# Two-layer decoder trunk: the last stage's gather ring packed, dense tiles of two keys in one 4 KB run per partition, six buffers

**Profile.** The page is one execution under the profiler, slowest core; times in us unless marked ns, Lnnn a source line. Parts: engine busy times, 40 slices in busy tenths (PEclk is TensorE's granted clock), DMA queues, the critical chain, the costliest instruction groups (busy, mean ns, idle before and its releaser), DMA issues.

```text
span 3207.7 us, 22526 instructions
## 1 busy us (share of the span) xinstructions
PE 2058.5 (64%) x6761; PEld 1085.1 (34%) x6761; DVE 2306.9 (72%) x2923; ACT 618.5 (19%) x1768; POOL 1749.0 (55%) x1045
## 2 busy tenths in 40 slices
PE   8997697553677652646377763566676330397996
PEld 4957243221222321323122232332333320262642
DVE  1219955677777679666977479867887999886675
ACT  1110121000111101110011112110124980240600
POOL 0204543256666547534766556644567888765383
PEclk9998999877899986779699987788898555699999
DMA  9679999999999999999999999999999999999897
GB/s 332 249 263 406 420 420 420 421 420 421 422 422 421 413 420 413 421 410 422 419 421 421 421 410 413 421 421 418 399 416 419 422 421 422 416 388 408 320 398 300
DMA packets 234262, 1285.53 MB, mean 401 GB/s; under 512 B 25569, under 2 KB 25633, under 8 KB 122017
## 3 DMA queue, kind: packets, MB, share of 16 engines
q0 software_dynamic: 147728, 1007.75, 76.3%
q1 hardware_dynamic: 86416, 276.38, 22.1%
HBM read 1281.94 MB, written 2.10 MB: 400 GB/s over the span
## 4 chain that ended last, share of the span: by engine, by line
DMA 28%; issue 24%; POOL 22%; PE 19%; DVE 5%; ACT 1%; POOLq 0%; DVEq 0%; SPq 0%; PEldq 0%; ACTq 0%
POOL ring L634 22%; DMA ring<-in_peer_v,eidx 10%; DMA ring<-in_peer_u,eidx 8%; PE ps L1231 5%; DMA ring<-in_peer_v_tiles 4%; PE ps L1258 3%; PE ps L1031 3%; PE ps L1015 3%; DVE X L1759 2%; DMA HT<-in_peer_wq 2%; DMA PR<-in_w_in 2%; PE ps L1249 2%; PE ps L1168 2%; DMA kdup<-in_peer_v_tiles 1%; DMA ring<-in_w_in 1%
## 5 line engine op out<-in xcount | busy, mean ns | idle before, releaser
L1749 DVE CUSTOM_DVE_ANT_0 kdup<-ring,H 128x2048 bf16<-128x2048 f32 x512 | 1173.3, 2292 | 312.4 <-DMA ring<-in_peer_u,eidx 299.7
L634 POOL DMA_INDIRECT ring<-in_peer_u,eidx x512 | 920.9, 1799 | 793.2 <-DVE dots L1749 597.0
L634 POOL DMA_INDIRECT ring<-in_peer_v,eidx x512 | 804.9, 1572 | 476.4 <-DVE X L1759 151.7
L1759 DVE SCALAR_TENSOR_TENSOR X<-ring,wgt,X 128x1024 f32<-128x1024 f32 (+3 forms) x384 | 516.5, 1345 | 205.2 <-DMA ring<-in_peer_v,eidx 193.9
L1231 PE MATMUL ps<-ring,KT 128*128 128x512 f32 (+1 forms) x1024 | 440.7, 554 | 199.7 <-DMA ring<-in_peer_v,eidx 157.4
L1231 PEld LDWEIGHTS ps<-ring,KT 128*128 128x128 f32 x1024 | 177.6, 193 | 439.7 <-issue 324.8
L1759 DVE SCALAR_TENSOR_TENSOR X<-ring,gate,X 128x1536 f32<-128x1536 f32 (+1 forms) x127 | 205.1, 1615 | 55.6 <-DMA ring<-in_peer_v,eidx 54.8
L1231 PE MATMUL ps<-ring,A 128*128 128x512 f32 x416 | 203.3, 611 | 64.2 <-ACT A L761 33.8
L1249 PE MATMUL ps<-gain 128*128 128x64 f32 (+1 forms) x768 | 130.9, 326 | 114.6 <-ACT gain L780 114.6
L761 ACT ACTIVATE KT<-ident,wgt 128x128 f32<-128x128 f32 x224 | 89.2, 402 | 452.3 <-PE ps L1231 452.2
L1249 PEld LDWEIGHTS ps<-gain 128*128 128x128 f32 x768 | 124.3, 237 | 127.8 <-ACT gain L780 124.5
(11 more groups left out here) (385 smaller groups left out, 2528.6 us busy)
## 6 DMA issues: line engine op xcount, KB each, us to landing
ring<-in_w_in SPq DMA_DIRECT2D x17, 2048.0 KB, 12.8
PR<-in_peer_wq SPq DMA_DIRECT2D x30, 1024.0 KB, 16.1
PR<-in_w_out SPq DMA_DIRECT2D x24, 1024.0 KB, 13.5
ring<-in_peer_v_tiles SPq DMA_DIRECT2D x88, 256.0 KB, 19.1
PR<-in_w_in SPq DMA_DIRECT2D x24, 768.0 KB, 14.5
ring<-in_w_out SPq DMA_DIRECT2D x8, 2048.0 KB, 8.3
A<-in_peer_wq SPq DMA_DIRECT2D x15, 1024.0 KB, 16.1
A<-in_w_out SPq DMA_DIRECT2D x12, 1024.0 KB, 12.5
```

The lines of the kernel that those rows point to most:

```text
L634: pool.indirect_dma_start(ring[:, n % RING, 0:columns(phase)], None, table, bass.IndirectOffsetOnAxis(eidx[:, b, n:n + 1], 0)).then_inc(la ...
L1749: V.tensor_tensor_reduce(out=junk, in0=ring[:, s % RING, :], in1=H[:, b, :], scale=1.0, scalar=0.0, op0=ALU.mult, op1=ALU.add, accum_out=t ...
L1759: V.scalar_tensor_tensor(out=acc, in0=ring[:, n % RING, 0:cols], scalar=weights[:, n:n + 1], in1=acc, op0=ALU.mult, op1=ALU.add).then_inc( ...
```

**Old kernel.**

| | us |
|---|---|
| median of 3 runs | 3210.77 |
| lowest, highest | 3209.26, 10519.03 |
| the profiled execution, whole | 3209.5 |
| its span in the profile | 3207.7 |
| PE, DVE, ACT, POOL busy | 2058.5, 2306.9, 618.5, 1749.0 |

**Task.**

```
ue = u[eidx]                      # (token, 8 heads, 16 experts, 2048)
ve = v[eidx]
act = gelu(einsum('thkd,td->thk', ue, xb))
return einsum('thk,thkd->td', (g * act), ve)
...
x = x + peer_ffn(rms_norm(x, g_ffn), wq, keys, u, v)
return rms_norm(x, norm_final)
```

**Patch.** Four edits, all in how layer 1's `v` is brought in:

- The dense tiles are of two first keys (`TILE_KEYS`): the table is laid out ahead of the launch as 64 tiles of 512 KB, in which a partition's two rows of 512 columns stand one behind the other. A tile is then 128 rows of 4 KB. TensorE multiplies the tile's two keys one after the other, and releases the tile after both.
- There are six buffers of 1024 columns in place of twelve of 512: four in `ring`, one in `kdup`, one in `PR`.
- To make room, the places of the gather ring are packed in phase 5 from slot 96 on and in phase 7: place k is columns 1536k to 1536k + 1535 of the flattened ring, so that columns 12288 to 16383 hold the four tiles.
- TensorE's share of phase 7 is slots 40 to 71 in place of 42 to 73. `LAST_AT` gains a last place, 91. The guard in `joint_sum` and the bounds of `SHARED[5]` are as before in effect.

```diff
-SHARED = {1: (24, SLOTS), 3: (24, SLOTS), 5: (8, SLOTS), 7: (42, 74)}
+SHARED = {1: (24, SLOTS), 3: (24, SLOTS), 5: (8, 128), 7: (40, 72)}
...
-TBUFS = 12
+TILE_KEYS = 2
+TILES = NKEY // TILE_KEYS
+TBUFS = 6
...
-        def tail(m):
-
-            k = m % TBUFS
-            if k < RING:
-                return ring[:, k, GCOLS:D]
-            spare = kdup[:, :] if k < RING + 2 else PR[:, 8192:9216]
-            return spare[:, k % 2 * DCOLS:(k % 2 + 1) * DCOLS]
+        flat_ring = flat(ring)
+
+        def rows_of(phase, n):
+
+            if phase == 7 or phase == 5 and n >= EARLY:
+                return flat_ring[:, n % RING * GCOLS:(n % RING + 1) * GCOLS]
+            return ring[:, n % RING, 0:columns(phase)]
+
+        def tile_of(m):
+
+            k, size = m % TBUFS, TILE_KEYS * DCOLS
+            if RING * GCOLS + (k + 1) * size <= RING * D:
+                return flat_ring[:, RING * GCOLS + k * size:RING * GCOLS + (k + 1) * size]
+            return (kdup[:, 0:size], PR[:, 8192:8192 + size])[k - TBUFS]
...
-            for m in range(NKEY):
+            for m in range(TILES):
                 if m >= TBUFS:
                     sp.wait_ge(dense_used, m - TBUFS + 1)
-                sp.dma_start(tail(m), peer_v1_tiles[m]).then_inc(dense_loaded[m % TBUFS], 16)
+                sp.dma_start(tile_of(m), peer_v1_tiles[m]).then_inc(dense_loaded[m % TBUFS], 16)
...
-                    pool.indirect_dma_start(ring[:, n % RING, 0:columns(phase)], None, table,
+                    pool.indirect_dma_start(rows_of(phase, n), None, table,
...
-                    act.wait_ge(dense_used, HALF)
+                    act.wait_ge(dense_used, TILES // 2)
...
-                                                ring[:, n % RING, first + at:first + at + width],
+                                                rows_of(phase, n)[:, first + at:first + at + width],
...
-                    for b in range(NB):
-                        last = nc.tensor.matmul(bank(DENSE_BANKS[b], w=DCOLS), gates_at(b, m), tail(m),
-                                                start=(m == 0), stop=(m == NKEY - 1))
+                    rows = tile_of(m).rearrange("p (s n) -> p s n", s=TILE_KEYS)
+                    for s in range(TILE_KEYS):
+                        i1 = TILE_KEYS * m + s
+                        for b in range(NB):
+                            last = nc.tensor.matmul(bank(DENSE_BANKS[b], w=DCOLS), gates_at(b, i1), rows[:, s, :],
+                                                    start=(i1 == 0), stop=(i1 == NKEY - 1))
                     last.then_inc(dense_used, 1)
...
-                    hot_keys(BATCHES + n - EARLY, 0)
+                    if n < EARLY + BATCHES:
+                        hot_keys(BATCHES + n - EARLY, 0)
...
-            LAST_AT = tuple(range(6, 87, 5))
+            LAST_AT = tuple(range(6, EARLY, 5))
...
-    given = dict(inputs, peer_v1=v[:, 0:GCOLS], peer_v1_tiles=v[:, GCOLS:].reshape(NKEY, NKEY, DCOLS))
+    tiles = v[:, GCOLS:].reshape(TILES, TILE_KEYS, NKEY, DCOLS).transpose(0, 2, 1, 3)
+    given = dict(inputs, peer_v1=v[:, 0:GCOLS], peer_v1_tiles=tiles.reshape(TILES, NKEY, TILE_KEYS * DCOLS))
```

More of the change, by code:

```diff
@@ L1458, in _ @@
             pe.wait_ge(hot_put, 2 * BATCHES)
-            dense(0, HALF)
+            dense(0, TILES // 2)
             pe.wait_ge(merged, 3)
@@ L1464, in _ @@
             pe.wait_ge(hot_put, 3 * BATCHES)
-            dense(HALF, NKEY)
+            dense(TILES // 2, TILES)
             pe.wait_ge(merged, 4)
@@ L1758, in weigh @@
                 acc = X[:, b, 0:cols]
-                V.scalar_tensor_tensor(out=acc, in0=ring[:, n % RING, 0:cols], scalar=weights[:, n:n + 1], in1=acc,
+                V.scalar_tensor_tensor(out=acc, in0=rows_of(phase, n)[:, 0:cols], scalar=weights[:, n:n + 1], in1=acc,
                                        op0=ALU.mult, op1=ALU.add).then_inc(ring_free, 1)
@@ L1768, in last_weigh @@
                     cols = slice(i * (GCOLS // 2), (i + 1) * (GCOLS // 2))
-                    last = V.scalar_tensor_tensor(out=X[:, 1, cols], in0=ring[:, n % RING, cols], scalar=gate[:, 1, n:n + 1],
+                    last = V.scalar_tensor_tensor(out=X[:, 1, cols], in0=rows_of(phase, n)[:, cols], scalar=gate[:, 1, n:n + 1],
                                                   in1=X[:, 1, cols], op0=ALU.mult, op1=ALU.add)
@@ L1799, in add_dense @@
             def add_dense(b):
-                dve.wait_ge(dense_used, NKEY)
+                dve.wait_ge(dense_used, TILES)
                 cols = X[:, b, GCOLS:D]
```

**After the run.** Run time went down by 0.81%.

The changed kernel takes 3183.51 us, the median of 4 runs (3180.71 to 3183.91); the kernel before, run beside it, 3210.02 us. The ratio is 0.9919, with a 95% interval of 0.9899 to 0.9938: about 26 us less. One run of the kernel before (10519.03 us) lies far from all others; the ratio leaves it out, and without it the median before is 3209.26 us. The forecast was 3178, with a range of 3168 to 3194. The profiled execution took 3183.9 us, with a span of 3182.1.

A forecast was written before the change was run, and what follows sets the result against it. Tiles came too slowly for TensorE's dense stretches, whose overrun stopped the gathers. −23.7 − 9.8 + 1 = −32.5 us takes the profiled 3209.5 to 3177, and the median to 3178 us; range 3168 to 3194.

The forecast's parts named there:

- my first rival: Last stage: DMA shares stay as they are, tiles keep 5.05 us per two keys; −0.8 us, 3209 us; chance 0.11.
- The prices: DMA time of 128 rows of r KB: 0.081 + 0.300·r us; 6 KB gather 1.885, 2 KB tile 0.68, 4 KB tile 1.28.
- the dear end, 1.40: Upper price in us of a 4 KB-row tile, from 4 KB rows beside 8 KB gathers; 1.28 was taken.
- rival 3: Dense stretches: 4 KB rows are dear beside gathers, so the kernel gets slower, up to 3225 us; chance 0.04.
- Stretch B: First dense products, from 2849.84 to 2983.7: TensorE stops waiting for tiles, 110.1 us in place of 133.8, −23.7.
- Stretch C: 32 slots shared with TensorE, up to 3054.05: chain of 70.4 us untouched by the edits, apart from 1 us for lateness.
- the gathers' margin: Start of the shared slots: slot 40 lands 1 to 6 us before TensorE is free; 1 us put on this.
- rival 2: First dense stretch shrinks but the last does not, as gathers fall behind or something else paces the end: 3186 us; chance 0.14.
- Stretch D: Last dense products, after the shared slots: ends with the gathers, 126.7 us of DMA in place of 136.5, −9.8.
- The tail and the other edits: From the first dense add to the span's end, 17.2 us, unchanged; earlier share, packing and buffers add nothing further: 0.
- The formula of the prediction: DMA cost as a fixed part per row plus a part per KB; two 2 KB rows beside gathers take 5.13 us.

The follow-up runs named there:

- e1: Kernel before with only TensorE's shared slots moved to 40 to 71, tiles, buffers and ring as before: 3208.31 us, ratio 1.0001.
- e4: Changed kernel with tiles of one key in 12 buffers, ring still packed, shared slots still 40 to 71: 3207.86 us, ratio 0.9998.
- e7: Changed kernel with four tile buffers in place of six: 3183.77 us, ratio 0.9917.
- e3: Changed kernel with each tile's 4 KB per partition fetched as two rows of 2 KB from two places: 3209.25 us, ratio 1.0002.
- e5: Changed kernel with block 1's dense products left out, so that the tiles' own pace shows: 3187.1 us, ratio 0.9929.
- e6: Changed kernel with each tile's 4 KB per partition fetched as four rows of 1 KB: 3256.08 us, ratio 1.0144.
- e2: Changed kernel with TensorE's shared slots put back to 42 to 73: 3183.86 us, ratio 0.9924.
- e8: Changed kernel with TensorE's shared slots at 44 to 75: 3187.21 us, ratio 0.9926.
- e9: Changed kernel with TensorE's shared slots at 36 to 67: 3186.61 us, ratio 0.9927.

**Why the prediction was right, and where its sum was off.**

**The cause is the row length, and it alone.** The prediction put the whole gain on that edit and nothing on the others. e1 (share) and e4 (packing) are at no difference from the kernel before, e7 (buffers) at none from the changed kernel, and e3, which keeps all but the row length, gives 3209.25 us. Its stretches, 131.6, 70.5 and 139.0, are those that my first rival gave for unchanged shares (131.2, 70.4, 138.3); the rival is out because e3 and the changed kernel differ in nothing but rows. (e3's two rows stand in two places of memory; in e4 the rows of 2 KB stand one behind the other, and its time is the same as e3's to 0.1%.)

**The prices held.** A tile of 4 KB rows costs 1.28 us beside 6 KB gathers (e5), so the dear end, 1.40, and with it rival 3 are out. e3's 4.94 us a tile was to be 5.13, and e6's gathers, 2.30 apart, 2.27. The Trainium skill ("DMA: Bandwidth & Descriptors", section "SWDGE vs HWDGE vs iDMA") says that a DMA engine switches only at the boundary of a packet, and that a packet preferably holds up to 4096 bytes; by that two 2 KB rows should share like one 4 KB row. These runs agree with the switching at packets, but not with packets of several rows: the profile counts 77200 packets of SP's queue in the changed kernel and 85392 in e3, 8192 more, one for each row more (64 tiles of 128 partitions; the last section counts the turns), and the times are 3183.51 and 3209.25 us.

**Stretch B: right.** 110.1 us, and −23.8 for the −23.7 of the sum: dense at 3.43 us per tile, TensorE the bound.

**B's start: 0.9 us later, not in the sum.** Counted from SP's first tile (2774.37 before, 2773.88 after) it is 1.4 us later, 76.9 for 75.5. That the new tiles take their larger share already while they are first filled, beside phase 5's last gathers, is a guess: in e4, with rows of 2 KB, it is 78.5, and in e7, with rows of 4 KB, 75.8. The cause stays open.

**Stretch C: the term was there, and too small: +3.0 for +1.** It stood for the gathers' margin at C's start, which I put at 1 to 6 us. Slot 40's gather went out at 2937.76 and landed 21.5 us later, at 2959.3: 1.4 us before TensorE was free, the low end. Slots 41 to 43 follow 3.0 us apart, since tiles are still being loaded (out at 2957.48 and 2960.9, 7.3 us to landing), and a margin of 1.4 does not cover that. VectorE's sums of the first slots wait for gathers, its one-hot rows come after these sums, and through ScalarE TensorE gets them 3.0 us apart (the waits of 0.56 for ScalarE above): four steps of 2.7 to 3.0 in place of 2.19. That is rival 2's mechanism at 3 us of size.

The margin was near its low end because gathers on their way were counted as landed. "Slots to about 6.5 have landed" was put at B's start; but a gather took 6.3 to 6.8 us there from issue to landing. When B began, at 2850.75, slot 4's (out at 2843.62, 6.7 us) had just landed: 5 slots, so slot 40, the 41st, needed 36 gathers and not 33.5.

**Stretch D: −5.8 for −9.8, the step that was mis-sized.** "47.5 gathers at 1.885 and 52 tiles at 0.68" was to be the whole of D, and I held it confirmed by 3179.0 against 3178.22, "where the last tiles landed". That row was misread. At 3178.22 TensorE waited for the last time, with 28 matmuls, seven tiles, still to do; the tiles behind that one landed later. The DMA of the kernel before, 3030 to 3200 in 40 slices of 4.25 us, shows it:
```profile
GB/s 428 422 405 400 382 358 286 388 422 410 409 408 411 410 409 408 408 408 412 406 409 413 410 402 410 413 409 408 410 410 411 410 407 409 401 238 4 0 0 0
```
The slice from 3178.75 still has 238 GB/s, so the last bytes came some 2.5 us into it, at about 3181. The sum was short already before. Where it was short shows in the changed kernel. VectorE gets slot 83 at 3052.59 and slot 109 at 3131.24. In between 26 gathers and 23 tiles landed (tiles 41 to 63, issued from 3048.26 to 3123.8 and landing 7.5 us later): 49.0 + 29.4 = 78.4 us by prices, 78.65 measured. After that 18 slots took 33.80 us, 1.88 each. So the prices are right to 0.4% for all but the first 18.4 us of D. For these the sum had 14.2: 5.5 gathers and 3 tiles. The 4.2 us missing are a wrong state at D's start, 4.1 of them in two parts. The first windows of D:
```profile
3034.22:3042.72 8.50, 8.50 (x20) 3.91 (x21) 8.32 (x6) 0.00 (x0) 6.98 (x6) 1.00 0.95 350
3042.72:3052.59 9.87, 9.87 (x24) 4.37 (x23) 8.86 (x5) 0.00 (x0) 8.29 (x6) 1.00 1.02 421
3052.59:3131.24 78.65, 78.65 (x184) 34.77 (x183) 47.28 (x27) 0.00 (x0) 28.08 (x27) 1.00 1.02 415
```
350 GB/s for 8.5 us, where 415 is the full rate, are 1.3 us; a loss of that kind I had counted for B (2 us) and not for D. The other 2.8 us are 1.5 gathers that I took for landed, the same miscount as at B's start: in C gathers go out 2.18 us apart, so the last of them are still on their way. POOL in order of time:
```profile
3029.27 0.94 POOL L643 DMA_INDIRECT ring<-in_peer_v,eidx  x1 [1.25 <-DVE X L1771]
3031.46 1.48 POOL L643 DMA_INDIRECT ring<-in_peer_v,eidx  x1 [1.25 <-PE ps L1240]
3033.64 1.15 POOL L643 DMA_INDIRECT ring<-in_peer_v,eidx  x1 [0.70 <-issue]
```
These are slots 77, 78 and 79 (counted back from slot 127 at 3152.97); at 3034.22 the last was 0.6 us old, while "6.5 ahead" of 72 had half of slot 78 landed. Slot 76's (out at 3027.09) took 6.6 us to land and slot 77's 6.3, so 77 slots had landed, not 78.5. In the kernel before it was 79 and not 80.5: slot 78's (out at 3046.92) took 6.0 us, and slot 79's (3049.10) landed only after D had begun. With 51 gathers, 26 tiles and the 1.3 us the sum for D is 130.7, as measured. The 1.3 us are worked out from the rate and not tested apart. The shortfall is 3.9 to 4.9 us in five kernels whose D ends with gathers:

| D, us | changed | e2 | e7 | e8 | e9 |
|---|---|---|---|---|---|
| by the sum | 126.7 | 122.9 | 129.2 | 119.1 | 134.2 |
| measured | 130.7 | 127.7 | 133.7 | 124.0 | 138.1 |
| short by | 4.0 | 4.8 | 4.5 | 4.9 | 3.9 |

**The tail and the other edits: 0, as forecast.** 17.2 us from the first add to the end of the span in both. Together −23.8 + 0.9 + 3.0 − 5.8 = −25.7, and the first add moves from 3190.54 to 3164.95, −25.6. The sum was −32.5.

**What to carry to other kernels.**

Where two queues share the DMA engines row by row, the length of a row sets the share: lengthen the rows of the stream whose consumer waits, up to the point where that consumer is bound by its own work, and no further (e5). Work that needs both streams may then have a new best place, near the point where neither stream waits (here the profiles point to slot 40 to 42, about 4 us better than 36 or 44). And a sum of prices is confirmed by where the last transfer landed, not by where its consumer last waited; the state with which a stretch begins, transfers on their way and an unfed queue, is a term of its own.

**What was not expected of the hardware.**

The turns can be counted. The profile gives the packets of each queue (q0 is POOL's, q1 SP's; then packets, MB, share of the 16 engines). While gathers and tiles both wait, in e3 from 3100 to 3170 and in e6 from 3106 to 3174:
```profile
DMA packets 7744, 28.61 MB, mean 409 GB/s; under 512 B 658, under 2 KB 658, under 8 KB 7743
...
q0 software_dynamic: 3870, 21.12, 73.8%
q1 hardware_dynamic: 3873, 7.47, 28.8%
```
```profile
q0 software_dynamic: 4261, 23.27, 84.8%
q1 hardware_dynamic: 4261, 4.23, 18.0%
```
So a gather is 144 packets, and a tile 144, 272 or 528 with one, two or four rows per partition. With a gather every 2.60 us in e3 (VectorE's sums from 3123.42 to 3180.70, 22 steps) and every 2.30 in e6, a tile takes 272 / 144 × 2.60 = 4.91 us and 528 / 144 × 2.30 = 8.43 us; measured were 4.94 and 8.44. With one row per partition it takes as long as a gather (e5, nine of nine). The formula of the prediction, which counts rows alone, gave 5.13 and 9.1.

In e8 TensorE waited 9.4 us before C. The first two slots after that took 4.83 and 4.09 us (2970.30 to 2975.13 and on to 2979.22) in place of 2.19, with four matmuls in 2.90 and 2.87 us in place of 1.51; that is nearly all by which C's 75.1 us exceed 70.5. The granted clock was 0.81 from 2950 to 2975, 0.92 in the next 25 us and 1.00 (2.4 GHz) after that; in the changed kernel, without that wait, it was 1.00 from 2950 on.
